# Reordering the front of a decoder step: past keys and values in other slots, memory attention in one interleaved chain

**Profile.** How to read it: one execution, slowest core, us unless ns; L and a number is a source line. 1 busy time by engine, 2 the same in 40 slices (tenths; PEclk the granted TensorE clock), 3 DMA queues, 4 the chain that set the end, 5 groups by cost and what they waited for, 6 DMA issues and landing times.

```text
span 1371.2 us, 16132 instructions
## 1 busy us (share of the span) xinstructions
PE 1275.7 (93%) x6658; PEld 544.6 (40%) x6658; DVE 409.5 (30%) x661; ACT 223.4 (16%) x464; POOL 25.4 (2%) x44
## 2 busy tenths in 40 slices
PE   6998768898689999999999999999999999999997
PEld 3466645344546333333333333333333333333332
DVE  1237560233225223222232223222232222232223
ACT  2116343111432001000110001110010010001000
POOL 0011110000000000000000000000000000000000
PEclk9999898899898999999999999999999999999999
DMA  9363039944184999999999999999999999999994
GB/s 340 118 214 136 0 114 355 367 148 167 35 320 171 373 429 427 428 428 427 427 426 427 428 428 427 427 428 428 427 428 427 428 428 428 428 428 426 427 427 186
DMA packets 54546, 470.78 MB, mean 343 GB/s; under 512 B 6305, under 2 KB 6561, under 8 KB 27860
## 3 DMA queue, kind: packets, MB, share of 16 engines
q1 hardware_dynamic: 52724, 463.69, 81.9%
q0 software_dynamic: 1760, 6.14, 1.2%
HBM read 463.94 MB, written 5.88 MB: 343 GB/s over the span
## 4 chain that ended last, share of the span: by engine, by line
PE 66%; DMA 19%; DVE 9%; ACT 4%; issue 1%; SPq 0%; DVEq 0%; ACTq 0%
PE PS L1019 24%; PE PS L1090 13%; DMA arena<-in_w_gate_up 6%; PE PS L998 6%; DMA ring<-in_w_gate_up 6%; DMA params<-in_w_gate_up 6%; PE PS L415 4%; PE PS L442 2%; PE PS L737 2%; DVE arena L1700 2%; PE PS L779 2%; DVE arena L1698 1%; DVE arena L1695 1%; PE PS L1078 1%; ACT arena L2021 1%
## 5 line engine op out<-in xcount | busy, mean ns | idle before, releaser
L1019 PE MATMUL PS<-ring,arena 128*64 128x512 f32 x1376 | 312.2, 596 | 3.9 <-DMA ring<-in_w_gate_up 3.7
L1680 DVE TENSOR_TENSOR X<-X,PS 128x1024 f32<-128x1024 f32 (+1 forms) x99 | 120.3, 1217 | 539.8 <-PE PS L998 539.8
L1019 PEld LDWEIGHTS PS<-ring,arena 128*64 128x64 f32 x1376 | 93.6, 136 | 212.2 <-issue 186.9
L1090 PE MATMUL PS<-ring,params 128*64 128x512 f32 x688 | 154.7, 597 | 0.0
L1019 PE MATMUL PS<-arena 128*64 128x512 f32 x496 | 113.3, 596 | 4.0 <-DMA arena<-in_w_gate_up 3.9
L998 PE MATMUL PS<-arena 64*128 64x512 f32 x396 | 111.2, 640 | 0.9 <-ACT arena L2031 0.9
L2021 ACT ACTIVATE arena<-arena 128x512 f32<-128x512 f32 x32 | 20.1, 629 | 533.8 <-DVE arena L1695 533.8
L1090 PEld LDWEIGHTS PS<-ring,params 128*64 128x64 f32 x688 | 46.5, 137 | 104.2 <-issue 104.2
L1019 PEld LDWEIGHTS PS<-arena 128*64 128x64 f32 x496 | 33.9, 137 | 79.5 <-issue 67.6
L1043 PE MATMUL PS<-arena 128*128 128x256 f32 x256 | 63.8, 392 | 0.0
L1695 DVE TENSOR_SCALAR arena<-PS 128x512 f32<-128x512 f32 x32 | 22.1, 692 | 133.5 <-PE PS L1019 133.5
(11 more groups left out here) (341 smaller groups left out, 1133.9 us busy)
## 6 DMA issues: line engine op xcount, KB each, us to landing
ring<-in_w_gate_up SPq DMA_DIRECT2D x86, 2048.0 KB, 31.3
ring<-in_w_down SPq DMA_DIRECT2D x43, 2048.0 KB, 33.8
arena<-in_w_gate_up SPq DMA_DIRECT2D x31, 2048.0 KB, 33.3
arena<-in_w_down SPq DMA_DIRECT2D x11, 2048.0 KB, 33.0
params<-in_w_gate_up SPq DMA_DIRECT2D x11, 2048.0 KB, 32.2
params<-in_w_down SPq DMA_DIRECT2D x10, 2048.0 KB, 32.8
ring<-in_w_in SPq DMA_DIRECT2D x6, 2048.0 KB, 17.4
ring<-in_cache_win_k SPq DMA_DIRECT2D x4, 2048.0 KB, 10.2
```

Source lines behind the costliest of these rows:

```text
L1019: last = mm(PS[64 * half:64 * half + 64, GU_BANKS[nb], :], XT[i // GROUP][:, k, i % GROUP, :], w[:, k % 2, c:c + 512], start=False, stop=k ...
L1090: last = mm(PS[64 * half:64 * half + 64, DOWN, :], AT[:, k % 4, 64 * (k // 4):64 * (k // 4) + 64], w[:, k % 4, half * 512:(half + 1) * 512 ...
L1680: v.tensor_tensor(x, x, PS[0:n, b:b + 2, :], ALU.add).then_inc(sem("scatter_added"), 1)
```

**Old kernel.**

| | us |
| --- | --- |
| time, median of three runs (1370.69 to 1374.45) | 1371.06 |
| the profiled execution | 1373.38 |
| its span in the trace | 1371.2 |
| TensorE matmul busy | 1275.7 (93%) |
| VectorE busy | 409.5 (30%) |
| ScalarE busy | 223.4 (16%) |
| transfers, mean of the span | 343 GB/s, 470.78 MB |

**Reference program.**

```python
# one layer: 256 prompt tokens and 8 sequences of 4 new tokens, D_MODEL = 1024
h = RMSNorm(x); q, k, v, z, dt, xBC = split(h @ w_in)
x += [attention(q, k, v, cached window) | ssd(xBC, dt, z, state)] @ w_out

def memory_kv(mem, in_gain, w_k, w_v, k_gain):
    hm = rmsnorm(mem, in_gain)
    k = rmsnorm((hm @ w_k).reshape(bsz, n, MEM_HEADS, MEM_HEAD_DIM), k_gain)
    v = (hm @ w_v).reshape(bsz, n, MEM_HEADS, MEM_HEAD_DIM)
    return k, v                       # for the prompt; 256 rows, 4 heads of 128

def memory_attend(h, mem_k, mem_v, w_q, q_gain, w_o):   # x += this(RMSNorm(x))
    q = rmsnorm((h @ w_q).reshape(bsz, l, MEM_HEADS, MEM_HEAD_DIM), q_gain)
    sc = jnp.einsum('blhd,bmhd->bhlm', q, mem_k.astype(jnp.float32)) * (MEM_HEAD_DIM ** -0.5)
    p = jax.nn.softmax(sc, axis=-1)
    o = jnp.einsum('bhlm,bmhd->blhd', p, mem_v.astype(jnp.float32)).reshape(bsz, l, MEM_WIDTH)
    return o @ w_o                    # samples read cache_mem_k, cache_mem_v (8 x 256 rows)

x += moe_ffn(RMSNorm(x))              # top 4 of 32 experts, 12 MB of weights each
```

**Modification.** The list of units puts the window keys K2 and K3 in slots 5 and 4 and ahead of all values, and puts the values after them; all later units have other slots. Half of the sample states' update moves ahead of the scores, and the states are stored in two halves. The second group's window scores are computed before the first group's values are weighed, with a buffer of its own (SS). In memory attention the value projection, the turning of cached keys, the queries and the scores of prompt and samples run as one mixed list; the turned cached keys go back into their own slot in place of the buffer KTM, and several buffers become pairs. ScalarE's and VectorE's lists follow the same order. No arithmetic is left out or added.

```diff
          ("z", 3, 1, "proj_ready", 9), ("xbc0", 4, 1, "xbc_ready", 4), ("xbc1", 5, 1, "xbc_ready", 8),
-         ("h0", 0, 1, "states_stored", 16), ("Kold", 1, NB, "scores_s_ready", 2), ("K0", 2, 1, "scores_s_ready", 1),
-         ("K1", 3, 1, "scores_s_ready", 1), ("scratch", 4, 0, "y_carried_ready", 2), ("V0", 5, 1, "att_rows_ready", 1),
-         ("V1", 4, 1, "att_rows_ready", 1), ("Vold", 2, NB, "att_rows_ready", 2), ("K2", 3, 1, "scores_s_ready", 2),
-         ("K3", 0, 1, "scores_s_ready", 2), ("V2", 5, 1, "att_rows_ready", 2), ("V3", 4, 1, "att_rows_ready", 2),
-         ("wout0", 1, 1, "mixed_ready", 5), ("wout1", 0, 1, "mixed_ready", 5), ("wmk", 3, 1, "mkv_ready", 2),
-         ("wmv", 2, 1, "mkv_ready", 4), ("wmq", 5, 1, "mq_ready", 3), ("wmo", 4, 1, "mixed_ready", 10),
-         ("mem0", 1, 2, "att_rows_ready", 3), ("mem1", 0, 2, "att_rows_ready", 3),
-         ("mem2", 3, 2, "att_rows_ready", 4), ("mem3", 2, 2, "att_rows_ready", 4)]
+         ("h0", 0, 1, "states_stored", 32), ("Kold", 1, NB, "scores_s_ready", 2), ("K0", 2, 1, "scores_s_ready", 1),
+         ("K1", 3, 1, "scores_s_ready", 1), ("scratch", 4, 0, "y_carried_ready", 2), ("K2", 5, 1, "scores_s_ready", 2),
+         ("K3", 4, 1, "scores_s_ready", 2), ("V0", 2, 1, "att_rows_ready", 1), ("V1", 3, 1, "att_rows_ready", 1),
+         ("Vold", 0, NB, "att_rows_ready", 2), ("V2", 1, 1, "att_rows_ready", 2), ("V3", 5, 1, "att_rows_ready", 2),
+         ("wout0", 4, 1, "mixed_ready", 5), ("wout1", 2, 1, "mixed_ready", 5), ("wmk", 3, 1, "mkv_ready", 2),
+         ("wmv", 0, 1, "mkv_ready", 4), ("wmq", 1, 1, "mq_ready", 3), ("wmo", 5, 1, "mixed_ready", 10),
+         ("mem0", 4, 2, "att_rows_ready", 3), ("mem1", 2, 2, "att_rows_ready", 3),
+         ("mem2", 3, 2, "att_rows_ready", 4), ("mem3", 1, 2, "att_rows_ready", 4)]
...
-        SS = ar(6272, 5 * P + NTS)
+        SS = [ar(6272, 5 * P + NTS), ar(1152, 5 * P + NTS)]
...
-        MOM = ar(14208, MH * MD)
-        PTM = ar(15232, 2, MH, P)
-        KTM = ar(16256, 2, MH, NM)
+        MOM = [ar(14208, MH * MD), ar(14720, MH * MD)]
         MP = ar(16256, 2, D)
-        SS2 = ar(10496, NM)
+        PTM = [ar(15232, 2, MH, P), ar(16256, 2, MH, P)]
+        PTC = [ar(17280, 2, P), ar(17536, 2, P)]
+        SSC = [ar(17792, NM), ar(18048, NM)]
...
-        MKV_BANKS = (5, 6, 7, 5)
+        MKV_BANKS = (5, 6, 4, 2)
+        MEM_ORDER = (0, 2, 1)
+
+        def cached_key_block(n):
+
+            return slot(f"mem{n // 4}", 2, 2, 2, MH * MD)[:, 0, n // 2 % 2, n % 2, :]
+
+        def cached_key_bank(n):
+            return ((6, 7) if n < 10 else (0, 1) if n < 12 else (4, 5))[n % 2]
...
-        WEIGHTS = [ring[:, 5], ring[:, 0], ring[:, 1], ring[:, 2], ring[:, 3], ar(14724, UNIT), ar(5376, UNIT),
-                   ring[:, 4], pr(SPARE2, UNIT)]
-        WEIGHTS_LOADED = ["slot5_loaded", "slot0_loaded", "slot1_loaded", "slot2_loaded", "slot3_loaded",
-                          "spare0_loaded", "spare1_loaded", "slot4_loaded", "spare2_loaded"]
+        WEIGHTS = [ring[:, 0], ring[:, 4], ring[:, 2], ring[:, 3], ring[:, 1], ar(14724, UNIT), ar(5376, UNIT),
+                   ring[:, 5], pr(SPARE2, UNIT)]
+        WEIGHTS_LOADED = ["slot0_loaded", "slot4_loaded", "slot2_loaded", "slot3_loaded", "slot1_loaded",
+                          "spare0_loaded", "spare1_loaded", "slot5_loaded", "spare2_loaded"]
...
-            pe.wait_ge(sem("state_rows_kept"), 1)
             add_states(0)
-            turn_keys(10, 20)
+            turn_keys(10, 15)
+            add_states(1)
+            turn_keys(15, 20)
...
-            def weigh_past(g):
+            def turn_past_probs(g):
 
                 pe.wait_ge(sem("exp_ready"), 3 + g)
                 for j in range(6):
                     w = P if j < 5 else NTS
-                    last = nc.tensor.transpose(PS[0:w, 3 + j // 4, j % 4 * P:(j % 4 + 1) * P],
-                                               SS[:, j * P:j * P + w], ident)
+                    bank, col = 4 * (j // 4), j % 4 * P
+                    if j == 4:
+                        pe.wait_ge(sem("kt_kept"), 38)
+                    last = nc.tensor.transpose(PS[0:w, bank, col:col + P], SS[g][:, j * P:j * P + w], ident)
                 last.then_inc(sem("probs_turned"), 1)
+
+            def weigh_past(g):
+
                 for name in (f"V{2 * g}", f"V{2 * g + 1}", "Vold"):
                     loaded(name)
                 pe.wait_ge(sem("probs_s_kept"), 2 * (g + 1))
+                if g:
+                    pe.wait_ge(sem("att_rows_kept"), 1)
                 for j in range(6):
                     for b in range(4):
                         batch = 4 * g + b
...
             score_keys(0)
-            add_states(1)
 
             for t in range(3):
                 n = ROWS[t]
...
-            turn_keys(20, 24)
-            pe.wait_ge(sem("kt_kept"), 24)
+            turn_keys(20, 40)
             pe.wait_ge(sem("y_turned_kept"), 3)
+            turn_past_probs(0)
+            score_keys(1)
             weigh_past(0)
-            turn_keys(24, 40)
+            turn_past_probs(1)
             own_heads(0)
-            score_keys(1)
             weigh_past(1)
...
+            pe.wait_ge(sem("att_kept"), 2)
+            loaded("wout0")
+            mix_out(0, 0)
             own_heads(1)
...
+            loaded("wout1")
+            mix_out(0, 1)
+            pe.wait_ge(sem("mix_ready"), 1)
+            mix_out(1, 0)
+            mix_out(1, 1)
+            for k in range(KT):
+                for c in range(4):
+                    last = mm(PS[32 * c:32 * c + 32, 4, 0:256], mixT[:, k, SEQ:NTOK],
+                              wout(c // 2)[:, k, c % 2 * 256:(c % 2 + 1) * 256],
+                              start=k == 0, stop=k == KT - 1, tile_position=(0, 32 * c))
+            last.then_inc(sem("mixed_ready"), 1)
...
+            def turn_cached_keys(n0, n1):
+
+                for n in range(n0, n1):
+                    if n % 4 == 0:
+                        loaded(f"mem{n // 4}")
+                    pe.wait_ge(sem("ktm_kept"), max(n - 1, 0))
+                    for h in range(MH):
+                        last = nc.tensor.transpose(PS[:, cached_key_bank(n), h * P:(h + 1) * P],
+                                                   cached_key_block(n)[:, h * P:(h + 1) * P], ident)
+                    last.then_inc(sem("ktm_turned"), 1)
...
+            def score_cached(g):
+
+                for u in range(2):
+                    M = slot(f"mem{2 * g + u}", 2, 2, 2, MH * MD)
+                    for h in range(MH):
+                        for b in range(2):
+                            r = 64 * u + 32 * b
+                            last = mm(PS[r:r + 32, 4 + g, 0:NM], QMB[:, h, 4 * g + 2 * u + b, :],
+                                      M[:, 0, b, :, h * P:(h + 1) * P],
+                                      start=h == 0, stop=h == MH - 1, tile_position=(0, r))
+                    last.then_inc(sem("mscores_s_ready"), 1)
...
             pe.wait_ge(sem("residual_ready"), 3)
             transpose_rows(XN, (0, 1, 2), 5)
+            pe.wait_ge(sem("mkv_kept"), 2)
+            turn_cached_keys(0, 2)
+            loaded("wmq")
+            pe.wait_ge(sem("cols_ready"), 4)
+            memory_queries(0, 0, 4)
+            turn_cached_keys(2, 4)
+            memory_queries(0, 4, KT)
+            turn_cached_keys(4, 6)
             pe.wait_ge(sem("cols_ready"), 6)
...
             w = slot("wmq", KT, 512)
...
             for k in range(KT):
                 for h in range(MH):
                     last = mm(PS[32 * h:32 * h + 32, 2, 0:MD], hT[:, k, SEQ:NTOK], w[:, k, h * MD:(h + 1) * MD],
                               start=k == 0, stop=k == KT - 1, tile_position=(0, 32 * h))
             last.then_inc(sem("mq_ready"), 1)
+            turn_cached_keys(6, 8)
+            memory_queries(1, 0, 4)
+            turn_cached_keys(8, 10)
+            memory_queries(1, 4, KT)
 
             pe.wait_ge(sem("mk_normed"), 1)
...
+            pe.wait_ge(sem("ktm_kept"), 10)
             for t in range(2):
                 for h in range(MH):
                     last = nc.tensor.transpose(PS[:, 6 + t, h * P:(h + 1) * P], MK[:, t, h, :], ident)
                 last.then_inc(sem("mk_turned"), 1)
...
+            pe.wait_ge(sem("mq_normed"), 2)
+            turn_queries(0)
+            turn_queries(2)
+            loaded("wmv")
+            memory_rows(2, 0, 4)
+            pe.wait_ge(sem("mq_kept"), 3)
+            turn_cached_keys(10, 12)
+            memory_rows(2, 4, KT)
+            pe.wait_ge(sem("mq_normed"), 3)
+            pe.wait_ge(sem("mq_turned_kept"), 1)
+            turn_queries(1)
             pe.wait_ge(sem("mk_turned_kept"), 2)
...
+            score_memory(0)
+            pe.wait_ge(sem("mq_turned_kept"), 5)
+            pe.wait_ge(sem("mkv_kept"), 3)
+            score_cached(0)
+            pe.wait_ge(sem("ktm_kept"), 12)
+            pe.wait_ge(sem("mq_turned_kept"), 6)
```

(250 more changed lines are left out.)

129 lines of the change are left out of this document (23 added, 106 removed).

**Forecast.** The expert phase sets the end, transfers always busy at 424 GB/s and TensorE 877 of 895 us, so front savings carry through: 10 + 13 + 3 + 2 = 28 us off 1371 gives 1343, said as 1345 us for later filling, range 1333 to 1360.

**After the run.** Run time went down by 3.2%.

The changed kernel takes 1329.53 us (median of four, 1329.05 to 1332.23) beside 1372.76 us for the kernel before on the same chip: ratio 0.968, 95% interval 0.9642 to 0.9719. That is some 43 us faster. I had said 1345 us and at best 1333, so the direction was right and the size outside the range.

The account below looks back on a forecast made before the run.

Parts of the forecast that it names:

- my 26: Whole kernel: gains of 28 us off 1371 us give 1343; a little lost to later filling, so 1345 us.
- 2 set aside for later filling: Routing before the experts: filling the nine units later has room, transfers only 0.66 busy; a little lost, 1343 to 1345.
- the front's gain comes off the end one for one: Expert phase: starts with nine units full, runs at TensorE's rate; front savings come off the end almost one for one.
- I take 10 us of gain, not 15.7: Window attention, 200 to 254 us: TensorE idles 15.7 us; values still have to pass, so 10 us of gain.
- 18.7 MB: Window attention: bytes still to pass there, at 357 and 333 GB/s with transfers 0.97 and 0.88 busy.
- 2 us "by the clock": Memory attention, clock 0.90 before: a denser TensorE may return 2 us by the clock.
- 13 + 3: Memory attention gaps: about 13 us from value projection, turned keys and two buffers; 3 us more around the queries.
- should cover about 13 us: Memory attention: value projection put into TensorE's 15 us of gaps, with turned keys and paired buffers, covers about 13 us.
- The way to end slower: Values behind the states' store hold TensorE longer than K3; ScalarE's in-order copies stall the mixed chain; 1378 us; slower 0.05.

**Why the prediction was right in direction and 15 us short.**

The forecast was 1345 us (1333 to 1360); measured were 1329.5 us. The main cause of the 43 us is the order of work in two stages of the front: in memory attention the four groups (two prompt tiles, two sets of samples) now run in each other's gaps and the cached keys are turned ahead of need, 105.3 to 81.0 us; in window attention all keys are loaded before the values and scored before the first weighing, so that little work stands behind the last load, 59.9 to 44.7 us. With the value projection put ahead of the chain (1328.6 us) and then the groups back in series the kernel took 1347.1 us, 18.5 us more; with only the second scores and the first weighing exchanged back it took 1346.1 us, 16.6 us more than the full change. With one part of the change alone the kernel took 1358.7 us (window) and 1348.5 us (memory), ratios 0.987 and 0.980, whose product, 0.967, is close to the 0.968 of both together. In the traces the gain is 44 us, and my 26 were 18 short: 8 in window attention, 6 in memory attention, 2 set aside for later filling, and 2 in stages that I had left at nothing. (The 15 us of the forecast are less, because the profiled execution before was 2.3 us above its median.)

**Right: the front's gain comes off the end one for one.** I argued that the experts start full and run at a fixed rate. From the first expert matmul to the end it took 929.0 us before, 928.3 after, and 927.4 to 928.7 us in six variants of the two kernels, whose experts started between 398 and 428 us. Later filling of the nine buffers cost nothing: in the 46 us of routing the transfers rose from 267 to 335 GB/s. The 2 us that I had set aside for it were not needed.

**Mis-sized: "I take 10 us of gain, not 15.7" in window attention.** Measured were 18.1 us by the start of the output projection (254.3 to 236.2), 2.9 of them ahead of the first scores, where kernels with the same work up to there differ by up to 4.7 us. I named the store of the states and the load of K3 (the last window keys) as what the change takes off, 22.7 us of waiting, and cut the gain to 10 us because the values still have to pass. Both waits did leave the chain, but a load of values (13.4 us) took their place, and the last load that TensorE waited for landed no earlier than before: K3 at 228.5 us then, the last values at 229.2 us now. What I left out is the work behind that load. Behind K3 stood turning, scores, softmax and weighing with their short waits, 25.8 us up to the output projection; behind the last values stands only their weighing, 7.1 us. With K3 put back behind the store, which was still issued early, the stretch lost only 3.7 of its 15.2 us (1333.0 us). The new slots also make V2 and V3 (the last window values) wait for the second scores, and that is paid for by computing these ahead of the first weighing: with this order alone undone the two loads were issued at 228.9 in place of 215.3 us (221.3 before the change), the stretch took 60.5 us and nothing of the gain was left. Slots and order are not separate amounts, and the new order on the old slots was not run. How much the earlier store of the states gives was not run by itself.

I had also charged 18.7 MB to the stretch at 357 and 333 GB/s. The last weighing needed only what had passed by 229.3 us: 19.0 us at 374 GB/s and 14.0 us at 405 GB/s, 12.8 MB; the output weights came behind it. The Trainium skill, DMA: Bandwidth & Descriptors, section "Where 436 GB/s comes from", puts the HBM limit near 358 GB/s a core, for two cores that share a stack, and the port limit at 435. This launch on one core went past the first: 405 GB/s here, and 424 in the experts of the kernel before, nearly all read from HBM.

**Mis-sized: 2 us "by the clock".** TensorE's busy time in the memory stage fell by 8.7 us. The idle time, 19.9 to 4.2 us, fell by 15.7 us. That this is close to the 13 + 3 that I had said is luck, for what filled the gaps is another thing (below). The busy times of the single lines add up to 87.2 us before and 82.5 us after, so 4.7 us of the 8.7 are in the matmuls; the other 4.0 us are overlap of one group's last matmul with the next group's first, which the engine's busy time counts once. In the matmuls, the prompt tiles' scores, turned weights and weighing gave 4.1 us: 14.1 us before, at a clock of 0.76 (mean matmuls of 503, 350 and 356 ns), 10.0 us after (386, 273 and 278 ns). The cached scores gave 2.1 us: four bursts of 16 matmuls took 1.92 to 1.95 us each, two bursts of 32 now 2.75 and 2.62 us. About 1 us is per-token sums moved behind the stage, and 2.2 us were lost on the query matmuls (653 in place of 595 ns). So at most 4.1 us go to the clock. Those shares are read from the traces; no run separates clock, burst and overlap.

**Wrong: the value projection, put into the gaps of memory attention, "should cover about 13 us".** With the projection back ahead of the chain and all else kept, the kernel took 1328.6 us, no more than the 1329.5 us of the full change, and TensorE idled 3.5 us in the memory stage in place of 4.2. Inside the chain it filled some 3.5 us of gaps, and where it had stood it opened a wait of 4.2 us for VectorE. What fills the gaps is the other groups' own work. With the projection ahead in both kernels, the groups in series took 68.7 in place of 52.8 us for the same 377 matmuls: 12 us more idle time, of which 4.0 us were a wait for the last cache that this kernel made for itself, and 4 us more busy time at a clock of 0.90 in place of 0.97. So 12 to 16 of the 24.3 us are the interleaving. The memory stage of the serial kernel, 96.5 us, was still 8.8 us shorter than before. These other 8 to 12 us I put down to turning the cached keys among the query matmuls (before, each pair of blocks waited for ScalarE's copies: 3.7 us of TensorE's waits) and to longer bursts of scores; how they divide was not run. The Trainium skill, Perfetto Trace Analysis, section "Matmuls", advises that independent groups rotate through PSUM banks so that the copy out of one overlaps the next group's matmuls. The trace agrees that other groups' matmuls can cover the copies: the waits for ScalarE and VectorE at scores, turned weights and weighing are 0.0 us after.

**The way to end slower did not come.** The values do wait for the queue (5.2 us in two waits before the weighing), but that is less than the 15.7 us of idle time it replaces, and the ScalarE copies held the turning of window keys for 6.2 us in eight waits, only 2.1 us of it behind the first scores, without undoing the gain.

**What to carry to other kernels.**

When short dependent chains of several independent groups stand one after another, the gaps of one can be filled with the next step of another; look there before moving foreign work in, which may fill a gap here and open one where it used to stand. Do not price a wait on the chain by its length: ask which load lands last, and how much work stands behind it. Here it landed at the same time as before, and its 25.8 us of work had become 7.1 us. Ask of each new slot which semaphore its load waits for: the last values now waited for the second scores, and without computing these first (13.6 us earlier) the stage gained nothing. Where a slot's old tenant has to be stored first, giving the next load another slot helps, but measure it with the rest in place: with an early store it was 4 us, not the 23 us that stood on the chain.

**What the runs showed of the hardware that I had not expected.**

The transfers of the window stretch kept 374 and 405 GB/s, where they had moved 357 and 333 in the old order. The busy time of the same matmuls depends on the company: 377 matmuls took 49.2 us interleaved and 53.3 us in series, by more overlap and by shorter matmuls, and the mean granted clock went with it (0.97 and 0.90). The start of the first window scores moved between profiled executions by up to 4.7 us (189.5 to 194.1 us in six kernels with the same work up to there), so stages are better compared by their lengths than by their clock on the span.
